# Sample tokens of a hybrid decoder layer: index keys turned once and copied to the other partitions, products ordered by half

## The diff under test

In `index_scores` the index pages are turned once, with transposes, into partitions 0 to 63. ScalarE copies the high part there and then copies it within SBUF to partitions 64 to 127; VectorE subtracts on 64 partitions; GpSimd copies the low part to partitions 64 to 127. Two semaphores count these copies, and TensorE waits for them. The products go half by half: all nine of the even heads' half, then all nine of the other. The stand-in products ahead of the loop are 24 instead of 36. In `mix_pages` the loop over the two halves moves outside the loop over the eight pages.

```diff
--- before.py
+++ after.py
@@ -1206,7 +1206,8 @@
         loads = [s.sem("q_new_in"), s.sem("kiT_in"), s.sem("w_in"), s.sem("w_rows_in"), s.sem("sel_in"), s.sem("floor_in")]
         q_new_in, kiT_in, w_in, w_rows_in, sel_in, floor_in = loads
         zeroed, spread_done = s.sem("zeroed"), s.sem("spread_done")
-        page_turned, seq_scored = s.sem("page_turned"), s.sem("seq_scored")
+        page_turned, hi_raised, lo_raised = s.sem("page_turned"), s.sem("hi_raised"), s.sem("lo_raised")
+        seq_scored = s.sem("seq_scored")
         sample_relu, sample_part, sample_sum, sample_done = (s.sem("sample_relu"), s.sem("sample_part"),
                                                              s.sem("sample_sum"), s.sem("sample_done"))
         head_scored, relu_done, head_added, masked = (s.sem("head_scored"), s.sem("relu_done"), s.sem("head_added"),
@@ -1247,6 +1248,16 @@
             pool.wait_ge(k_hi_done, 1)
             nc.gpsimd.tensor_tensor(k_lo[:, :], k_raw, k_hi[:, :], ALU.subtract).then_inc(k_lo_done, 1)
 
+            for b in range(DB):
+                for x in range(2):
+                    cols = slice(x * 512, (x + 1) * 512)
+                    if b or x:
+                        pool.wait_ge(lo_raised, 2 * b + x)
+                    else:
+                        pool.wait_ge(k_lo_done, 1)
+                    pool.wait_ge(past_lo_done, 2 * b + x + 1)
+                    nc.gpsimd.tensor_copy(past_lo[HD:P, b % 2, cols], past_lo[0:HD, b % 2, cols]).then_inc(lo_raised, 1)
+            pool.wait_ge(lo_raised, 2 * DB)
             for t in range(2, 4):
                 split_lo(pool, t)
             for t in range(2, TILES):
@@ -1266,38 +1277,29 @@
                     pe.wait_ge(past_lo_done, 2 * b)
                 for x in range(2):
                     for g in range(4):
-                        for half in range(2):
-                            last = nc.tensor.matmul(turned[half * HD:(half + 1) * HD, x, g * PS:(g + 1) * PS],
-                                                    pages[:, PAGES * b + 4 * x + g, :], ident[:, :], start=True, stop=True)
+                        last = nc.tensor.transpose(turned[0:HD, x, g * PS:(g + 1) * PS], pages[:, PAGES * b + 4 * x + g, :],
+                                                   ident[:, :])
                     last.then_inc(page_turned, 1)
 
-            def by_halves(out, q, b, k_high, k_low):
-
-                terms = ((wide_hi, k_high), (wide_hi, k_low), (wide_lo, k_high))
-                for n, (query, key) in enumerate(terms):
-                    for half in range(2):
-                        r = slice(half * HD, (half + 1) * HD)
-                        last = nc.tensor.matmul(out(half), query[r, q], key(r), start=(b == 0 and n == 0),
-                                                stop=(b == DB - 1 and n == 2))
-                return last
-
             turn(0)
-            idle_products(nc, big[:, 0:P], ident, 36)
+            idle_products(nc, big[:, 0:P], ident, 24)
             pe.wait_ge(wide_lo_done, 1)
             pe.wait_ge(k_lo_done, 1)
             for b in range(DB):
                 if b + 1 < DB:
                     turn(b + 1)
-                pe.wait_ge(past_hi_done, 2 * b + 2)
-                pe.wait_ge(past_lo_done, 2 * b + 2)
-                q = slice(b * P, (b + 1) * P)
-                for x in range(2):
-                    cols = slice(x * 512, (x + 1) * 512)
-                    by_halves(lambda half: big[:, (3 * half + x) * 512:(3 * half + x + 1) * 512], q, b,
-                              lambda r: past_hi[r, b % 2, cols], lambda r: past_lo[r, b % 2, cols])
-                cols = slice(SEQ + DT * b, SEQ + DT * (b + 1))
-                last = by_halves(lambda half: big[:, (3 * half + 2) * 512:(3 * half + 2) * 512 + DT], q, b,
-                                 lambda r: k_hi[r, cols], lambda r: k_lo[r, cols])
+                pe.wait_ge(hi_raised, 2 * b + 2)
+                pe.wait_ge(lo_raised, 2 * b + 2)
+                for half in range(2):
+                    r = slice(half * HD, (half + 1) * HD)
+                    q_h, q_l = wide_hi[r, b * P:(b + 1) * P], wide_lo[r, b * P:(b + 1) * P]
+                    for x in range(2):
+                        cols = slice(x * 512, (x + 1) * 512)
+                        split_product(nc, big[:, (3 * half + x) * 512:(3 * half + x + 1) * 512], q_h, q_l,
+                                      past_hi[r, b % 2, cols], past_lo[r, b % 2, cols], b == 0, b == DB - 1)
+                    cols = slice(SEQ + DT * b, SEQ + DT * (b + 1))
+                    last = split_product(nc, big[:, (3 * half + 2) * 512:(3 * half + 2) * 512 + DT], q_h, q_l,
+                                         k_hi[r, cols], k_lo[r, cols], b == 0, b == DB - 1)
                 last.then_inc(seq_scored, 1)
 
             idle_products(nc, turned[:, 0, 0:P], ident, 16)
@@ -1344,7 +1346,12 @@
                     act.wait_ge(page_turned, 2 * b + x + 1)
                     if b >= 2:
                         act.wait_ge(seq_scored, b - 1)
-                    nc.scalar.activation(past_hi[:, b % 2, cols], turned[:, x, :], ACT.Copy).then_inc(past_hi_done, 1)
+                    nc.scalar.activation(past_hi[0:HD, b % 2, cols], turned[0:HD, x, :], ACT.Copy).then_inc(past_hi_done, 1)
+                for x in range(2):
+                    cols = slice(x * 512, (x + 1) * 512)
+                    act.wait_ge(past_hi_done, 2 * b + x + 1)
+                    nc.scalar.activation(past_hi[HD:P, b % 2, cols], past_hi[0:HD, b % 2, cols], ACT.Copy
+                                         ).then_inc(hi_raised, 1)
             for t in range(2, 4):
                 split_hi(t)
             act.wait_ge(seq_scored, DB)
@@ -1380,7 +1387,7 @@
                 for x in range(2):
                     cols = slice(x * 512, (x + 1) * 512)
                     dve.wait_ge(past_hi_done, 2 * b + x + 1)
-                    nc.vector.tensor_tensor(past_lo[:, b % 2, cols], turned[:, x, :], past_hi[:, b % 2, cols],
+                    nc.vector.tensor_tensor(past_lo[0:HD, b % 2, cols], turned[0:HD, x, :], past_hi[0:HD, b % 2, cols],
                                             ALU.subtract).then_inc(past_lo_done, 1)
             dve.wait_ge(w_rows_in, 64)
             dve.wait_ge(sample_relu, 1)
@@ -1824,11 +1831,11 @@
                 pe.wait_ge(pages_in[b % SLOTS], 16 * (PAGES * (DB // SLOTS - 1) + SP_PAGES * (b // SLOTS + 1)))
                 pe.wait_ge(values_in[b % SLOTS], 16 * (PAGES - SP_PAGES) * (b // SLOTS + 1))
                 for G in range(2):
-                    for n in range(PAGES):
-                        for g in range(2):
-                            r = slice(g * HD, (g + 1) * HD)
-                            kv = 2 * G + g
-                            o = s_out_ps[r, G, :].rearrange("p (r t) -> p r t", t=NS)
+                    for g in range(2):
+                        r = slice(g * HD, (g + 1) * HD)
+                        kv = 2 * G + g
+                        o = s_out_ps[r, G, :].rearrange("p (r t) -> p r t", t=NS)
+                        for n in range(PAGES):
                             p = s_probsT[:, G, n, r].rearrange("p (r t) -> p r t", t=NS)
                             last = nc.tensor.matmul(o[:, :, DT * b:DT * (b + 1)],
                                                     pages[:, PAGES * (b % SLOTS) + n, kv * HD:(kv + 1) * HD],
```

## The computation

```python
def _idx_scores(qi, wi, ki):
    s = jnp.einsum('bthd,bsd->bths', qi.astype(F32), ki.astype(F32)) * (IDX_DIM ** -0.5)
    return jnp.einsum('bths,bth->bts', jax.nn.relu(s), wi.astype(F32))
...
def _sparse_attend(q, ks, vs, valid):
...
    logits = jnp.einsum('btgrd,btkgd->btgrk', qg, ks).astype(F32) * (d ** -0.5)
    logits = jnp.where(valid[:, :, None, None, :], logits, -jnp.inf)
    p = jax.nn.softmax(logits, axis=-1).astype(vs.dtype)
    o = jnp.einsum('btgrk,btkgd->btgrd', p, vs)
```

## Baseline

| | before |
|---|---|
| time, median of 3 | 3085.69 us (3083.0 to 3090.39) |
| profiled execution's own time | 3090.39 us |
| its span | 3088.7 us |
| mean granted TensorE clock | 0.957 |
| PE busy | 2907.8 us (94%) |
| DVE busy | 1530.8 us (50%) |
| ACT busy | 699.6 us (23%) |
| POOL busy | 575.5 us (19%) |

### One profiled run, no edit

One profiled execution on the slowest core, in us unless ns is written; L12 is line 12 of the kernel. 1 busy time (PEld: TensorE's weight loads), 2 busy tenths in 40 slices (PEclk: granted clock), 3 DMA queues, 4 the chain that ended last, 5 costly groups with the idle time before them and its releaser, 6 DMA issues. The chain is left out here.

```text
span 3088.7 us, 50931 instructions
## 1 busy us (share of the span) xinstructions
PE 2907.8 (94%) x19321; PEld 2810.8 (91%) x19321; DVE 1530.8 (50%) x3429; ACT 699.6 (23%) x1351; POOL 575.5 (19%) x330
## 2 busy tenths in 40 slices
PE   8999999999699986999989988879989999999998
PEld 7999999999699965999958987778979999999998
DVE  5333322223767639999924657656444222233323
ACT  5111111111323235222113444321032111111110
POOL 0121221112311012122132111122002111122120
PEclk9999999999799998999987998789999999999999
DMA  4111111111223112243263141225211111111111
GB/s 126 42 56 53 41 54 41 41 41 41 78 78 109 47 45 55 90 144 115 86 168 94 25 144 58 75 69 159 76 49 55 41 41 41 41 48 61 41 34 57
DMA packets 239301, 212.93 MB, mean 69 GB/s; under 512 B 26978, under 2 KB 216578, under 8 KB 239042
## 3 DMA queue, kind: packets, MB, share of 16 engines
q1 hardware_dynamic: 230594, 182.35, 19.9%
q10 hardware_dynamic: 4608, 17.30, 1.4%
q0 software_dynamic: 3968, 11.54, 1.4%
HBM read 167.94 MB, written 43.21 MB: 68 GB/s over the span
## 5 line engine op out<-in xcount | busy, mean ns | idle before, releaser
L271 POOL TENSOR_TENSOR ff_wlo<-ff_raw,ff_whi 128x1024 fp32r<-128x1024 f32 x124 | 298.6, 2429 | 1203.6 <-ACT ff_whi L369 1202.5
L567 DVE TENSOR_TENSOR ff_prod<-ff_silu,ff_gu 128x384 f32<-128x384 f32 x132 | 68.8, 521 | 806.8 <-ACT ff_silu L374 806.8
L97 PE MATMUL ff_dn<-ff_ahi,ff_whi 128*128 128x384 f32 (+1 forms) x1056 | 340.4, 322 | 8.2 <-DVE ff_alo L573 3.8
L97 PE MATMUL ff_gu<-front_hhi,ff_whi 128*128 128x384 f32 (+1 forms) x1056 | 340.6, 323 | 2.6 <-DVE front_hlo L511 2.3
L99 PE MATMUL ff_gu<-front_hhi,ff_wlo 128*128 128x384 f32 (+1 forms) x1056 | 339.4, 321 | 0.0
L98 PE MATMUL ff_gu<-front_hlo,ff_whi 128*128 128x384 f32 (+1 forms) x1056 | 339.4, 321 | 0.0
L99 PE MATMUL ff_dn<-ff_ahi,ff_wlo 128*128 128x384 f32 (+1 forms) x1056 | 339.2, 321 | 0.0
L98 PE MATMUL ff_dn<-ff_alo,ff_whi 128*128 128x384 f32 (+1 forms) x1056 | 339.2, 321 | 0.0
L97 PE MATMUL ff_gu<-rear_hhi,ff_whi 128*128 128x384 f32 (+1 forms) x1056 | 338.8, 321 | 0.0
L98 PE MATMUL ff_gu<-rear_hlo,ff_whi 128*128 128x384 f32 (+1 forms) x1056 | 338.6, 321 | 0.0
L99 PE MATMUL ff_gu<-rear_hhi,ff_wlo 128*128 128x384 f32 (+1 forms) x1056 | 338.5, 321 | 0.0
(11 more groups left out here) (336 smaller groups left out, 6236.9 us busy)
## 6 DMA issues: line engine op xcount, KB each, us to landing
ff_raw<-in_ffn_w_gate SPq DMA_DIRECT2D x44, 512.0 KB, 3.7
ff_raw<-in_ffn_w_up SPq DMA_DIRECT2D x44, 512.0 KB, 3.7
ff_raw<-in_ffn_w_down SPq DMA_DIRECT2D x44, 512.0 KB, 3.4
scratch_feat<-sel_stage ACTq DMA_DIRECT2D x32, 528.0 KB, 2.7
sel_raw<-in_w_in SPq DMA_DIRECT2D x28, 512.0 KB, 3.7
merge_gates<-scratch_feat SPq DMA_DIRECT2D x48, 176.0 KB, 2.7
tok_raw<-in_w_in SPq DMA_DIRECT2D x8, 1024.0 KB, 6.5
mix_pages<-in_cache_k SPq DMA_DIRECT2D x64, 128.0 KB, 2.1
```

What stands on the lines that cost most here:

```text
L97: nc.tensor.matmul(out, w_hi, x_hi, start=first, stop=False)
L271: nc.gpsimd.tensor_tensor(wlo[:, u, :], raw[:, u % RAW, :], whi[:, u, :], ALU.subtract).then_inc(w_lo_done, 1)
L567: nc.vector.tensor_tensor(prod[:, 0:w], act_out[:, b, 0:w], gu[:, b, 1, 0:w], ALU.mult).then_inc(prod_done, 1)
```

## Timing with the edit

Change in run time: +0.98%.

| | before | after |
|---|---|---|
| time, median | 3089.29 us | 3122.57 us |
| ratio, 95% interval | | 1.0098 [1.0077, 1.012] |
| profiled execution's own time | 3090.39 us | 3122.59 us |
| its span | 3088.7 us | 3120.9 us |
| mean granted clock | 0.957 | 0.946 |

The ratio puts the change at +30 us, and the two medians stand 33 us apart. The range of the prediction ended at 3119 us. The changed kernel's executions fall into two groups by their mean granted clock. Eight took 3117.9 to 3124.0 us at 0.946 or 0.947, and two took 3102.76 and 3107.3 us at 0.955. The trace is of the larger group. One further execution took 5697.75 us, at a granted clock of 1.00; it is counted as slow and left out of the ratio, and its cause is not known.

A forecast was written before the change was run, and what follows sets the result against it. The prediction took TensorE to bound the value products, at a granted clock of 0.50. It summed 3085.7 + 26 (value products) + 1 (index scores) = 3112 us, and predicted 3111 us, range 3092 to 3119.

The forecast's parts named there:

- a small term for the index scores: Index scores: sequence changes, an earlier loop start and the wait behind it, together -1 to +3 us, likeliest +1.
- Its own two terms: Index scores, per sequence: turn from 1.97 to 1.0 us by 8 transposes; six wide pairs up to 1.4 us more.
- a gain of 2 us only: Index scores: fewer idle products start the loop over the sequences about 2 us earlier.
- The term of the value products: Probabilities times value pages: a sequence goes from 3.59 to 6.8 us, 3.3 more; eight add 26 us.
- the scaling: Value products: state products' 0.21 us a record with 128 weight columns, taken as weight-load time; half the columns give 0.107.
- The extra copies of ScalarE and GpSimd: Index scores: the added copies fit into idle ScalarE and GpSimd time.
- the wait for a transfer behind the loop: After the index loop: the scores' reading waits until 1140.77 us for a DMA, 6 us after TensorE is done.
- The rival of the forecast: Value products: weight loads already go singly, 0.056 us each, so order costs nothing; 3085 us; chance of within 0.2%: 0.14.

The follow-up runs named there:

- The index part alone: The changed kernel with the old order of the value products in `mix_pages`; measured 1.0027 [1.0007, 1.0047] against the kernel before.

## Review

### Why the prediction was wrong

The prediction said: slower, because the value products lose their overlap (+26 us), with a small term for the index scores (+1 us); 3111 us, at most 3119. The direction was right. It measured 3122.57 us, ratio 1.0098 [1.0077, 1.012]. The loss has two causes of nearly equal size. The new order of the value products costs 17.7 us. The index stage costs 19.8 us, of which some 17 come from its loop running at 1.2 GHz in place of 2.4. One term was too large by 8 us and the other too small by 19, so that the total came near is in part luck.

**The main miss: the index loop was priced at the upper clock.** The forecast took the distances between products in the kernel before, 0.23 us for a pair in the two halves and so at most 0.46 for two behind each other, and allowed 0 to +0.8 us a sequence. It looked at the clock only in the value products. At the upper clock its figure holds: a sequence went from 3.73 to 4.07 us, +0.34, in each of the three traces where the granted clock was 1.00. (Its own two terms, 1.0 us less in the turn and up to 1.4 more in the products, add up to +0.4 at most, not +0.8; measured were 0.9 less and 1.26 more.) But in the trace of the changed kernel the loop ran at 0.50, 1.2 GHz. There a sequence takes 7.44 us, the loop 56.7 us instead of 27.8, and the index stage 19.8 us more than before. Seven more of the ten executions share that trace's time and mean granted clock, and the other two, of 3102.76 and 3107.3 us, lie inside the predicted range; that the loop's clock parts them is inferred, since only one execution was traced.

**Two parts of the change make that together, and neither does it alone.**
- The 12 stand-in products taken out (products of the identity with itself, whose result nothing reads) left TensorE idle for 2.46 us ahead of the second turn, where before it had been busy up to it. The granted clock was 1.00 in the work ahead and 0.50 right behind the gap. With the 12 put back into the changed kernel the loop ran at 1.00, the index stage took 116.0 us and not 133.5, and the time was 3105.36 us, 17 us less (13 less when each is counted against the kernel before that ran beside it). The forecast counted them as a gain of 2 us only. The gain was there: the loop did begin 1.9 us sooner in its stage.
- The order by halves keeps the clock down. A loop with the products of the two halves in turn and no stand-in products at all also began at 0.50, and had 1.00 from its second sequence on, in the one execution taken. The loop of the change, in which only one half of the array's rows multiplies at a time, stayed at 0.50 for 55 us with TensorE busy all the time. With the products in turn for the halves again and the short row of stand-in products kept, all seven executions lay within 3075.94 to 3081.68 us.

The order by halves doesn't bring the clock down by itself: with 36 stand-in products and no gap ahead, the loop in that order kept 1.00 to its end. The index part alone, the same code with 24 stand-in products, had a gap of 1.75 us in its traced execution and kept 1.00; its ten executions came out in two groups, five to five, at a mean granted clock of 0.957 to 0.961 and of 0.949 to 0.953. So whether the clock falls in the gap seems to vary from one execution to the next. The Trainium skill, in "TensorE: Matmul & The Clock Gate", Part 1, describes a clock that activity releases and idleness takes back; the rise behind the stand-in products and the fall behind the idle 2.46 us agree. The engine's records filled all of the 55.00 us in the loop and the clock stayed at 0.50, which doesn't agree with that if busy records count as activity, and there the measurement decides: a busy share of 100% was no protection.

**The term of the value products was too large.** The forecast gave +3.3 us a sequence, 26 us in all, by scaling a string with 128 weight columns, 0.21 us a record, down to 64 columns: 0.107. Measured was 5.80 us a sequence, 0.091 a record, +2.21 and 17.7 us in all; alone, this order cost 1.0057 [1.0038, 1.0076]. That the order costs is shown. The mechanism, loss of the overlap between the two halves of the array's columns, fits but is not shown directly: a record's own time stayed at 254 ns while the distance between records grew, and alternating between two sets of output columns within the half didn't bring the distance back (6.60 us a sequence). The Trainium skill, in "TensorEngine Tiling (Array Packing)", Key Properties, says that different tiles can load weights and multiply in parallel; 3.59 against 5.80 us for the same 64 records agrees. The step of this term that failed is the scaling: it made the whole of a record proportional to the weight columns, from one row with other columns on both sides. Two measured points, 64 columns with 8 moving and 128 with 4 moving, don't fix the law.

**What was right.** The extra copies of ScalarE and GpSimd cost nothing: TensorE didn't wait in the loop. The transposes save 0.9 us a sequence: with the old order of the index products and of the value products kept, a sequence fell from 3.73 to 2.81 us and the kernel became faster, 0.9975 [0.9964, 0.9987]. The value products ran at 0.50 before and after, as the forecast took it. And the wait for a transfer behind the loop absorbed part of the loss, from 5.7 us down to 0.2.

**The rival of the forecast**, that the order of the value products costs nothing because weight loads go one by one anyway (3085 us), is refuted by the 17.6 us of that order alone.

In short, the measured slowdown is the value products at +17.7 us and the index stage at +19.8 us, less some 5 us in the stages around them; of the 19.8 about 17 are the lower clock, by the stage's 116.0 us with the 12 stand-in products put back.

### What to carry to other kernels

Where a change takes filler work or the overlap of two array halves away, price the stretch at both clocks, and ask what the engine does just before it and whether the new work would win the upper clock back. Judge that by the granted clock in windows, not by the busy share: 55 us of unbroken records ran at 0.50. Good and bad parts of a change hide each other: the transposes with the old order of the index products made the kernel 0.25% faster, and the reordering beside them cost that and more.

### What the runs showed of the hardware

- Two loops, both begun at 0.50 and then with TensorE's records without a gap, differed inside by the order of products alone: with the two row halves in turn the upper clock came within the first sequence (4.8 us), with one half at a time not in 55 us. At 1.00, the loop with one half at a time kept it to its end (31 us).
- The clock fell to 0.50 toward the end of 2.46 us idle, ahead of which TensorE had been busy at 1.00 for some 4.6 us, and stayed at 1.00 over 1.75 us idle in another execution.
- The clock also fell while TensorE's records had no gap. In the trace of the value products that alternate between two output column sets they filled all of 1622.00 to 1628.00 us, where the clock went from 1.00 to 0.50 (0.68 on average), and the 58.00 us behind at 0.50. In the 2 us ahead of that stretch TensorE had been busy for 1.07.
- Float32 products with 64 weight columns and 8 moving columns at 0.50 took 0.056 us a record when the two halves of the output partitions alternated, 0.091 with eight products of one half in a row, and 0.103 when those also alternated between two output column sets. The last difference isn't explained.
